# RWKV stage of a two-block transformer kernel: twelve tiles rooted on their results, the normalised tiles made between them, head norms broadcast in one two-part pass, the decay column on ScalarE

## The diff under test

- `EARLY` goes from 6 to 12: tiles 0 to 11 are made from `U` and multiplied by the root on their results. The normalised tiles `Ha` are needed from tile 12 on, and are made in the loop over the key tiles, one a turn. On ScalarE and VectorE this loop now holds the weight split, the scaling, the root multiplication, the shift, the rounding, the rest and the square.
- On TensorE a head-norm sum comes one tile later than before, and `kk_sum(7)` still ahead of tile 12. Tile 12 moves ahead of `bn(0)`; in the later turns `rk_sum` moves between the two tiles.
- The head-norm broadcasts `bn`, `yb`, `yv` become one fp32r matmul each. The value lies in two parts, rounded in rows 0 to 15 and the rest in rows 32 to 47, with a second copy of the indicator in rows 32 to 47 of `H2`. For this each of the three chains gets a copy on ScalarE and a subtraction on VectorE more (the last one in place of a copy).
- The decay column goes from VectorE's `VCP` to ScalarE, between `Pp` and `Pi` and behind a wait for `Pp`.

```diff
-EARLY = 6
+EARLY = 12
...
# tensor_program, rw
-                    if j:
-                        kk_sum(j - 1)
+                    if j >= 2:
+                        kk_sum(j - 2)
                 rw_tile(11)
+                kk_sum(6)
                 kk_sum(7)
...
+                    if j == 0:
+                        rw_tile(12)
                     b = bank("bn", j)
...
-                    MM(b, heads2(j), BSF, start=True, stop=True).then_inc(*up("pe", "bn", j))
-                    if j < 7:
+                    MM(b, heads2(j), BSR, start=True, stop=True).then_inc(*up("pe", "bn", j))
+                    if 0 < j < 7:
                         rw_tile(12 + 2 * j)
-                        rw_tile(13 + 2 * j)
                     if j:
                         rk_sum(j - 1)
+                    if j < 7:
+                        rw_tile(13 + 2 * j)
...
# tensor_program, post
-                    MM(b, heads2(j), BSF, start=True, stop=True).then_inc(*up("pe", "yb", j))
+                    MM(b, heads2(j), BSR, start=True, stop=True).then_inc(*up("pe", "yb", j))
...
-                    MM(b, heads2(j), VRF, start=True, stop=True).then_inc(*up("pe", "yv", j))
+                    MM(b, heads2(j), VRR, start=True, stop=True).then_inc(*up("pe", "yv", j))
...
# scalar_program, rw
                 for j in range(8):
-                    if j >= 2:
-                        hi("rw", 2 + j)
+                    hi("rw", 2 + j)
+                    for need in due("act", ("dve", "sc", "hb", j)):
+                        act.wait_ge(*need)
                     shift(2 + j, 8 + j, Xt[j])
+                    ACTV(Ha[j][0], Yt[4 + j % 3], ACT.Copy).then_inc(*up("act", "hi", "hb", j))
...
-                ACTV(BS, PL[0:16, :], ACT.Sqrt).then_inc(*up("act", "rn"))
+                ACTV(Pp[0:16, :], PL[0:16, :], ACT.Sqrt).then_inc(*up("act", "rn"))
+                for need in due("act", ("dve", "rn0")):
+                    act.wait_ge(*need)
+                ACTV(BSR[0:16, :], Pp[0:16, :], ACT.Copy).then_inc(*up("act", "rnh"))
...
                     ACTV(Pp, Lc, ACT.Exp, scale=-KAPPA).then_inc(*up("act", "pp", j))
+                    for need in due("act", OWN):
+                        act.wait_ge(*need)
+                    ACTV(PC3[:, j, :], r3(Pp, 64)[:, :, 63], ACT.Copy).then_inc(*up("act", "pc", j))
                     ACTV(Pi, Lc, ACT.Exp, scale=KAPPA).then_inc(*up("act", "pi", j))
...
+                ACTV(BSR[0:16, :], PL[0:16, :], ACT.Copy).then_inc(*up("act", "bsh"))
...
# vector_program, rw
-                VCP(r3(H2[0:16, :], 64), bc(C("ident")[0:16, 0:16], 64)).then_inc(*up("dve", "h2"))
+                VCP(r3(H2R[0:16, :], 64), bc(C("ident")[0:16, 0:16], 64))
+                VCP(r3(H2R[32:48, :], 64), bc(C("ident")[0:16, 0:16], 64)).then_inc(*up("dve", "h2"))
...
                 for j in range(8):
-                    if j >= 2:
-                        lo("rw", 2 + j)
-                    if 2 + j < EARLY:
-                        rooted(2 + j)
+                    s = Yt[4 + j % 3]
+                    lo("rw", 2 + j)
...
+                    STT(s, Xt[j], P("norm_mix", j), km, MUL, MUL).then_inc(*up("dve", "sc", "hb", j))
+                    rooted(2 + j)
+                    split_lo(s, Ha[j], ("act", "hi", "hb", j), ("dve", "lo", "hb", j))
                     shift(2 + j, 8 + j, Xt[j])
+                rooted(10)
+                rooted(11)
...
-                TS(BS, BS, 1e-12, None, MAXOP).then_inc(*up("dve"))
+                TS(Pp[0:16, :], Pp[0:16, :], 1e-12, None, MAXOP).then_inc(*up("dve"))
...
-                REC(BS, BS).then_inc(*up("dve", "rn"))
+                REC(Pp[0:16, :], Pp[0:16, :]).then_inc(*up("dve", "rn0"))
...
+                TT(BSR[32:48, :], Pp[0:16, :], BSF[0:16, :], SUB).then_inc(*up("dve", "rn"))
...
-                    VCP(PC3[:, j, :], r3(Pp, 64)[:, :, 63])
...
-                VCP(BS, PL[0:16, :]).then_inc(*up("dve", "bs"))
+                TT(BSR[32:48, :], PL[0:16, :], BSF[0:16, :], SUB).then_inc(*up("dve", "bs"))
...
# post: the root of the output's head norm, VectorE (ScalarE's copy `vrh` stands between)
-                REC(VR, VR).then_inc(*up("dve", "vr"))
+                REC(sqt[0][0:16, :], sqt[0][0:16, :]).then_inc(*up("dve", "vri"))
...
+                TT(VRR[32:48, :], sqt[0][0:16, :], VRF[0:16, :], SUB).then_inc(*up("dve", "vr"))
```

More of the change, by code:

```diff
@@ L380, in build @@
             PC = sb(c1, "PC", 64)
-            BS, VFt, PC3 = BSF[0:16, :], tiles(VF), r3(PC, 8)
+            VFt, PC3, BSR, H2R = tiles(VF), r3(PC, 8), BSF.bitcast(F32R), H2.bitcast(F32R)
             with ExitStack() as c3:
@@ L1345, in rw @@
                 evac(("ss", "ha", 0), km, ACT.Sqrt, ("rt", "ha"), scale=1.0 / 1024, bias=EPSC)
-                for j in range(8):
-                    for need in due("act", ("dve", "sc", "hb", j)):
-                        act.wait_ge(*need)
-                    ACTV(Ha[j][0], Yt[4 + j % 3], ACT.Copy).then_inc(*up("act", "hi", "hb", j))
-                    if j == 2:
-                        hi("rw", 2)
-                    if j == 5:
-                        hi("rw", 3)
                 def shift(i, mu, out):
@@ L1398, in rw @@
                         hi("rw", 13 + 2 * j)
+                for need in due("act", ("pe", "rk", 7)):
+                    act.wait_ge(*need)
+                ACTV(BSR[0:16, :], PL[0:16, :], ACT.Copy).then_inc(*up("act", "bsh"))
                 here("act", "end", "rw")
@@ L1454, in post @@
                     act.wait_ge(*need)
-                ACTV(VR, PL[0:16, :], ACT.Sqrt, bias=LNEPS[0:16], scale=1.0 / 64).then_inc(*up("act", "vr"))
+                ACTV(sqt[0][0:16, :], PL[0:16, :], ACT.Sqrt, bias=LNEPS[0:16], scale=1.0 / 64).then_inc(*up("act", "vr"))
+                for need in due("act", ("dve", "vri")):
+                    act.wait_ge(*need)
+                ACTV(VRR[0:16, :], sqt[0][0:16, :], ACT.Copy).then_inc(*up("act", "vrh"))
                 here("act", "end", "po")
@@ L2228, in post @@
                     dve.wait_ge(*need)
-                REC(VR, VR).then_inc(*up("dve", "vr"))
+                REC(sqt[0][0:16, :], sqt[0][0:16, :]).then_inc(*up("dve", "vri"))
+                for need in due("dve", OWN, ("act", "vrh")):
+                    dve.wait_ge(*need)
+                TT(VRR[32:48, :], sqt[0][0:16, :], VRF[0:16, :], SUB).then_inc(*up("dve", "vr"))
                 for j in range(8):
```

21 lines of the change are left out of this document (10 added, 11 removed).

## What the kernel has to compute

```python
def rms_norm(x, w):
    y = x * rsqrt(mean(x * x, -1) + 1e-6)
    return y * w

def head_norm(y, eps):
    yc = y - mean(y, -1)
    return yc * rsqrt(mean(yc * yc, -1) + eps)

def rwkv7_branch(rw, mu, w0, w2, a0, a2, g2, k_k, k_a, r_k, ln_w, ln_b):
    rw = rw + (prev - rw) * mu              # prev: rw shifted by one token
    r, k, v, wl, al, gl = split(rw)         # 1024, 1024, 1024, 64, 64, 128 columns
    w = -softplus(-(w0 + tanh(wl) @ w2)) - 0.5
    decay = exp(-exp(w))
    a = sigmoid(a0 + al @ a2)
    gate = sigmoid(gl) @ g2
    kk = heads(k * k_k)                     # 16 heads of 64
    kk = kk / maximum(sqrt(sum(kk * kk, -1)), 1e-12)
    k = k * (1.0 + (a - 1.0) * k_a)
    o = scan of state over tokens with r, decay, k, v, kk, kk * a
    o = head_norm(o, 64e-5) * ln_w + ln_b
    bonus = sum(r * k * r_k, -1) * v
    return (o + bonus) * gate

rw = (rms_norm(x, norm_mix) @ w_in)[the 3328 columns of RWKV]
```

## Where the time went without the edit

| | |
|---|---|
| median of 3 runs | 4145.3 us (4144.3 to 4147.9) |
| profiled execution | 4148.1 us |
| its span | 4146.3 us |
| TensorE busy | 3834.6 us (92%) |
| VectorE busy | 2201.5 us (53%) |
| ScalarE busy | 1487.9 us (36%) |
| GpSimd busy | 131.7 us (3%) |
| mean granted clock of TensorE | 0.962 of 2.4 GHz |

### Profiler output for the unedited kernel

The page is one execution under the profiler, slowest core; times in us unless marked ns, Lnnn a source line. Parts: engine busy times, 40 slices in busy tenths (PEclk is TensorE's granted clock), DMA queues, the critical chain, the costliest instruction groups (busy, mean ns, idle before and its releaser), DMA issues.

```text
span 4146.3 us, 52047 instructions
## 1 busy us (share of the span) xinstructions
PE 3834.6 (92%) x22076; PEld 3066.7 (74%) x22076; DVE 2201.5 (53%) x3216; ACT 1487.9 (36%) x2515; POOL 131.7 (3%) x158
## 2 busy tenths in 40 slices
PE   7988889879799999999988999999999979999998
PEld 5668568767587688787876787888777758878886
DVE  5854536554543447476656544534575555454345
ACT  4632234223422334244254523322433544232233
POOL 0123000010000000000000000000000000000000
PEclk9999999889899999999999999999999989999999
DMA  3200112102131122323300032332232002322322
GB/s 123 66 3 3 42 62 96 51 31 97 61 122 56 61 97 85 93 89 92 111 12 8 31 97 92 102 92 94 86 107 77 1 16 61 96 95 90 103 87 81
DMA packets 90813, 297.53 MB, mean 72 GB/s; under 512 B 10067, under 2 KB 12627, under 8 KB 90196
## 3 DMA queue, kind: packets, MB, share of 16 engines
...
## 4 chain that ended last, share of the span: by engine, by line
PE 79%; DVE 13%; ACT 5%; issue 2%; POOL 1%; DMA 0%; SPq 0%; DVEq 0%; ACTq 0%
PE ps L621 20%; PE ps L622 19%; PE ps L623 19%; PE ps L1144 3%; PE ps L1163 3%; DVE wlo L1946 2%; ACT whi L1286 2%; PE ps L1154 2%; DVE ftm L1981 1%; PE ps L761 1%; PE ps L656 1%; PE ps L754 1%; PE ps L658 1%; PE ps L657 1%; PE ps L766 1%
## 5 line engine op out<-in xcount | busy, mean ns | idle before, releaser
L1946 DVE TENSOR_TENSOR wlo<-wraw,whi 128x1024 fp32r<-128x1024 f32 (+5 forms) x603 | 664.5, 1103 | 1391.5 <-ACT whi L1286 1385.2
L1286 ACT ACTIVATE whi<-wraw 128x1024 fp32r<-128x1024 f32 (+5 forms) x603 | 578.1, 959 | 1419.7 <-PE ps L623 1326.4
L621 PE MATMUL ps<-HH,whi 128*128 128x512 f32 x1816 | 722.3, 398 | 33.1 <-DVE wlo L1946 18.7
L623 PE MATMUL ps<-HH,wlo 128*128 128x512 f32 x1816 | 710.1, 391 | 0.0
L622 PE MATMUL ps<-HL,whi 128*128 128x512 f32 x1816 | 710.1, 391 | 0.0
L621 PEld LDWEIGHTS ps<-HH,whi 128*128 128x128 f32 x1816 | 342.9, 189 | 117.6 <-issue 24.4
L622 PEld LDWEIGHTS ps<-HL,whi 128*128 128x128 f32 x1816 | 342.8, 189 | 76.2 <-issue 6.1
L623 PEld LDWEIGHTS ps<-HH,wlo 128*128 128x128 f32 x1816 | 342.5, 189 | 72.4
L621 PE MATMUL ps<-HBh,whi 128*128 128x512 f32 x752 | 297.9, 396 | 6.8 <-DVE HBl L2485 6.3
L622 PE MATMUL ps<-HBl,whi 128*128 128x512 f32 x752 | 293.7, 391 | 0.0
L623 PE MATMUL ps<-HBh,wlo 128*128 128x512 f32 x752 | 293.6, 390 | 0.0
...
## 6 DMA issues: line engine op xcount, KB each, us to landing
...
```

The lines of the kernel that those rows point to most:

```text
L621: MM(b[0:m, :], hi[:, k, c0:c0 + m], x[0], start=(start and k == 0), stop=False)
L623: ins = MM(b[0:m, :], lo[:, k, c0:c0 + m], x[0], start=False, stop=(stop and k == n - 1))
L1286: ACTV(W.pair_of(n)[0], W.raw_of(n), ACT.Copy).then_inc(*up("act", "whi", n))
L1946: TT(l, W.raw_of(n), h.bitcast(F32), SUB).then_inc(*up("dve", "wlo", n))
```

## Expected

TensorE, busy 92% of the span, bounds most of the kernel, but `rw` has stops and late ScalarE/VectorE chains. Gains of 16.4 in `rw` and 4.9 in `post` from 4145.3 give 4124.0 us, range 4115 to 4132.

## Measured

The kernel needs nearly the same time, 0.41% less.

| | before | after |
|---|---|---|
| median of the runs | 4147.9 us (4144.3 to 4148.5, 5 runs) | 4129.3 us (4126.9 to 4131.8, 5 runs) |
| profiled execution, its span | 4148.1, 4146.3 us | 4129.3, 4127.5 us |
| TensorE busy | 3834.6 us | 3824.6 us |
| VectorE busy | 2201.5 us | 2206.5 us |
| ScalarE busy | 1487.9 us | 1489.6 us |

The ratio of the runs is 0.9959, with a 95% interval of 0.9944 to 0.9973: 18.6 us less, where I forecast 4124.0 (21.3 less) and a range of 4115 to 4132. The median lies 5.3 above the forecast and inside the range.

A forecast was written before the change was run, and what follows sets the result against it.

The forecast's parts named there:

- the encounter: Second loop of `rw`: VectorE running beside GpSimd's KR product costs 1.1 us a turn, not the decay copy itself.
- Start: Start of `rw`: second indicator copy adds about 0.65 us ahead of the reciprocal; first root multiplication moves from 33.07 to 33.7.
- The gap: Between root and first shift: normalised tiles leave, so shift(0) starts at 34.45 and the loop's first weight split at 39.7.
- The new loop: Key-tile loop: each turn a serial ScalarE-VectorE chain of 6.96 us, which sets the end; TensorE needs 6.62 a tile.
- Roots: Head-norm root: Sqrt at 98.7, bn0 possible at 104.3; tile 12 ahead of bn0 covers the longer chain, otherwise 7 us.
- The second loop: Second loop of `rw`: product behind GpSimd's KR product waits in the decay copy's place; turn 13.3 us, from 13.12.
- Rival 1: Second loop of `rw`: the decay copy's time really goes, turn 12.2, 3.6 us more gained, 4120.4 us; chance 0.15.
- TensorE's own period: Second loop of `rw`: one-pass bn shortens TensorE's turn from 14.0 to 13.5 us, letting rk(7) start at 205.6.
- Sum for `rw`: Stage `rw`: rk(0) at 116.1, rk(7) at 209.2, 0.7 us more at the end; gain 16.4 us.
- `post`: Stage `post`: first loop gains 3.8 us, root chain costs 1.3, last loop gains 2.4; 4.9 us, between 2 and 7.
- Rival 2: Loops of `post`: one pass saves nothing where it counts and 1.3 us is lost there, 4130.2 us; chance 0.15.
- Rival 4: New loop: turn near 9 us with hand-overs of 0.3, the 16.4 gone, time within 0.2%; chance 0.05.

The follow-up runs named there:

- x10: Changed kernel with the eight normalised tiles made back between the root and the first shift; median 4136.3 us.
- x4: Changed kernel with tile 12 behind bn(0) again; 16.5 us below the median of the kernel before.
- x1: Changed kernel with the three head-norm broadcasts back in two-pass f32, without rounding copies, subtractions and second indicator copy; 4133.6 us, ratio to before 0.9969.
- x5: Changed kernel with the same instructions of the new loop interleaved in another order on ScalarE and VectorE; 4117.7 us, ratio to before 0.9930.
- x7: Changed kernel with one more reciprocal, result unused, on VectorE in each turn of the new loop; median 4150.5 us.
- x2: Changed kernel with the decay column's copy back on VectorE, behind its product into KR; median 4123.5 us.
- x3: Changed kernel with GpSimd's product into KR made by VectorE instead; 23.7 us below the median of the kernel before.
- x11_d1: Changed kernel with one reciprocal, result unused, added on VectorE at the end of `rw` as a delay; median 4126.7 us.
- x12: Changed kernel with two reciprocals, results unused, added on VectorE at the end of `rw` as a delay; median 4130.5 us.

## Review

### Why the prediction was right, and where its steps missed

The direction and the size came from the sum, and the sum was 21.3 at the end of `post`, where the trace shows 20.8: 0.8 too much for `rw` and 0.3 too little for `post`. The experiments bear out its parts: the move out of the gap (x10), the cover (x4), one pass (x1), the serial chain (x5, x7), the encounter (x2, x3). The steps in their order:

- *Start.* The second indicator copy was put at 0.65 and is a cast at full speed: 0.68 like the one before it. In x11_d1, whose first tiles match those before, the reciprocal comes 0.75 later (30.43 against 29.68). In the kernel after it is 0.92, of which TensorE's slower first tiles are a part: x1 has no such cast and is still only 0.10 earlier (30.50 against 30.60).
- *The gap.* Shift(0) at 34.72 (34.45 forecast), first weight split of the loop at 39.96 (39.7).
- *The new loop.* 7.02 us a turn against a sum of 6.96, square 7 at 95.46 (94.8), idle ahead of kk_sum(7) 5.10 ("some 5"), its pair 1.89 (1.9). x5 and x7 confirm that this chain sets the end.
- *Roots.* Sqrt 99.38 (98.7), bn(0) with no idle, ScalarE's shift(10) at 104.36 (103.6). The step "without that cover it would cost 7 us" failed: 4.7 by x4.
- *The second loop.* 13.31 a turn (13.3), the product behind KR at 1.75 to 1.78. Rival 1 fell by x2 and x3. From shift(10) to rk(0) 12.52 (12.5). What I called a gain of 0.08 less a price of 0.25 was a net loss of 0.17 a turn, 1.3 us in all by x2: this part of the change was a mistake of the kernel, and the sum carried it rightly.
- *TensorE's own period.* Forecast 13.5 and a line that lets rk(7) start at 205.6; measured 13.6 and 207.04 (x3). Mis-sized by 1.4 us, with no effect on the time as long as VectorE is the later one.
- *Sum for `rw`.* 15.6 instead of 16.4: the miss is the start (0.3) and the loop's 0.06 a turn (0.5), 0.8 at shift(10) in all.
- *`post`.* Gain 5.2 by the last product (4.9): the first loop's turn is 2.25 and not 2.4, and up to the reciprocal 4.3 us go and not 3.8, since the change between one and two passes costs less than the 0.25 I took; the root chain cost 1.46 (1.3), the last loop 17.75 (17.7). Rival 2 fell by x1: 5.1.
- *"Everything after `post` waits for its end and is not changed."* This is the step that failed. The instructions are the same, the time is not: the lead at the end differs from the lead at 534 by -2.9 (x10) to +4.4 (x12), with -2.6 in the kernel after. The sum has no term for it, and only the 2 us under "median" in the range could hold it. The forecast's error of 5.3 is made of two halves. The traces differ by 18.8 and not 21.3, which is 2.5: 0.8 lost in `rw`, 0.3 and 0.6 gained in `post` and in the norm behind it, 2.6 lost later. The other half is the 2.8 that I took off because the profiled execution of before lay above the median of its first three runs. With five runs that median is 4147.9, and those 2.8 were mostly scatter. That the median fell inside the range owes something to luck: by x10 and x12 the later stages alone can move it by 7 us.
- *Rival 4's condition.* It was worked out wrongly. The chain changes the engine four times in a turn, so hand-overs of 0.3 instead of 0.04 make it 8.0 us and not 9, and would have taken 8.3 of the 16.4. With 7.02 measured the rival fell all the same.
